# Odd mixer: shifted copies of the gated activations, SBUF to SBUF instead of over a DRAM scratch

**Trace summary.** How to read it: one execution, slowest core, us unless ns; L and a number is a source line. 1 busy time by engine, 2 the same in 40 slices (tenths; PEclk the granted TensorE clock), 3 DMA queues, 4 the chain that set the end, 5 groups by cost and what they waited for, 6 DMA issues and landing times.

```text
span 1902.1 us, 30859 instructions; the slowest of 8 cores (1884.9 to 1902.1 us)
## 1 busy us (share of the span) xinstructions
PE 1558.0 (82%) x9349; PEld 829.3 (44%) x9349; DVE 1086.0 (57%) x2255; ACT 858.3 (45%) x2154; POOL 73.0 (4%) x181
## 2 busy tenths in 40 slices
PE   2536676678999998658999977999998756799997
PEld 1323433543444443224444433666446322466643
DVE  7847348437665432287664466777353338677735
ACT  3421550437554341367554136666333246666621
POOL 2000000000000000000000000000000000000000
PEclk9868697679999998869999988999999977899999
DMA  8110121435876028404766233665905740366351
GB/s 161 28 13 1 18 43 37 80 96 86 131 119 98 1 51 186 102 1 92 132 120 137 100 106 80 116 118 101 31 1 137 176 118 1 80 119 115 57 42 57
DMA packets 58281, 156.45 MB, mean 82 GB/s; under 512 B 23931, under 2 KB 24187, under 8 KB 48681
## 3 DMA queue, kind: packets, MB, share of 16 engines
q0 software_dynamic: 17888, 93.89, 29.4%
q1 hardware_dynamic: 40233, 60.60, 14.5%
HBM read 231.82 MB, written 18.07 MB: 131 GB/s over the span
## 4 chain that ended last, share of the span: by engine, by line
PE 63%; DVE 17%; DMA 8%; issue 6%; ACT 3%; SPq 1%; DVEq 1%; ACTq 0%; POOL 0%; POOLq 0%
PE bank L976 17%; PE bank L957 16%; PE bank L952 16%; DMA gsd<-arena 3%; DMA arena<-gsd 3%; PE bank L1180 2%; PE bank L904 2%; DVE arena L1971 2%; DVE arena L816 2%; PE bank L1154 2%; PE bank L1159 2%; DVE arena L2202 1%; DVE arena L741 1%; DVE arena L739 1%; PE bank L1653 1%
## 5 line engine op out<-in xcount | busy, mean ns | idle before, releaser
L952 PE MATMUL bank<-arena 128*128 128x512 bf16 (+2 forms) x1760 | 345.8, 340 | 2.8 <-ACT arena L768 1.7
L957 PE MATMUL bank<-arena 128*128 128x512 bf16 (+2 forms) x1760 | 344.7, 339 | 2.2 <-DVE arena L1044 2.2
L976 PE MATMUL bank<-arena 128*128 128x512 bf16 (+1 forms) x1496 | 326.3, 379 | 0.0
L1052 DVE SCALAR_TENSOR_TENSOR arena<-arena 128x512 f32<-128x512 f32 (+2 forms) x220 | 141.8, 645 | 191.8 <-ACT arena L1018 190.9
L957 PEld LDWEIGHTS bank<-arena 128*128 128x128 bf16 x1760 | 172.5, 98 | 139.1 <-issue 5.4
L952 PEld LDWEIGHTS bank<-arena 128*128 128x128 bf16 x1760 | 172.2, 98 | 138.3 <-issue 5.9
L976 PEld LDWEIGHTS bank<-arena 128*128 128x128 bf16 (+1 forms) x1496 | 145.2, 97 | 173.4 <-issue 0.4
L1013 ACT COPY arena<-bank 128x512 f32<-128x512 f32 (+2 forms) x220 | 110.5, 502 | 224.3 <-PE bank L952 224.3
L792 DVE SCALAR_TENSOR_TENSOR arena<-arena,bank 128x512 f32<-128x512 f32 (+1 forms) x136 | 91.0, 686 | 189.6 <-PE bank L976 161.1
L904 PE MATMUL bank<-arena 128*128 128x512 bf16 (+1 forms) x544 | 140.4, 414 | 32.7 <-ACT arena L1209 24.2
L780 ACT ACTIVATE bank<-arena 128x512 f32<-128x512 f32 (+1 forms) x136 | 81.5, 599 | 166.6 <-DVE arena L813 106.6
(11 more groups left out here) (252 smaller groups left out, 1805.7 us busy)
## 6 DMA issues: line engine op xcount, KB each, us to landing
arena<-w_gu POOLq DMA_DIRECT2D x44, 1024.0 KB, 10.3
arena<-w_dn POOLq DMA_DIRECT2D x44, 512.0 KB, 12.7
arena<-gsd SPq DMA_DIRECT2D x48, 263.0 KB, 9.4
arena<-xp SPq DMA_DIRECT2D x16, 512.0 KB, 8.0
arena<-lngb SPq DMA_DIRECT2D x8, 1024.0 KB, 11.4
arena<-w_inc POOLq DMA_DIRECT2D x8, 1024.0 KB, 10.7
yp<-arena SPq DMA_DIRECT2D x16, 512.0 KB, 2.8
gsd<-arena SPq DMA_DIRECT2D x16, 263.5 KB, 10.3
```

The lines of the kernel that those rows point to most:

```text
L952: ins = pe.matmul(gb[:, :n], sv[:, k, j * 128:(j + 1) * 128], XB[:, k, c0:c0 + n], start=k == 0, stop=k == 7)
L957: ins = pe.matmul(ub[:, :n], sv[:, k, 256 + j * 128:256 + (j + 1) * 128], XB[:, k, c0:c0 + n], start=k == 0, stop=k == 7)
L976: ins = pe.matmul(bk, HID[:, k, c:c + n], WDN[:, k, h * 512:(h + 1) * 512], start=k == 0, stop=k == NH - 1)
L1052: dve.scalar_tensor_tensor(aa[:, :p], g[:, 1:1 + p], colP(fcw + NH + hj), aa[:, :p], ALU.mult, ALU.add).then_inc(*S.tap1(st, l, r))
```

**Timings so far.**

| | before |
|---|---|
| median of 3 runs | 1906.92 us |
| the profiled execution: its own time / span of its slowest core | 1903.65 / 1902.1 us |
| TensorE matmul busy | 1558.0 us (82%) |
| VectorE busy | 1086.0 us (57%) |
| ScalarE busy | 858.3 us (45%) |
| mean granted TensorE clock, slowest core | 0.912 |
| convolution matmuls, L1180 | 70.3 us busy, 27.0 us idle before them |
| chain that ended last: PE / DVE / DMA | 63% / 17% / 8% |

**Task.**

```python
def _odd_mixer(x, cache, w_in, conv_w, conv_b, ln_g, ln_b, w_out):
    z = x @ w_in
    g = z[..., :D_C] * jax.nn.sigmoid(z[..., D_C:])
    h, new_cache = _causal_dwconv(g, cache, conv_w, conv_b)   # K_C = 31, D_C = 1024
    h = jax.nn.silu(_layer_norm(h, ln_g, ln_b))
    return h @ w_out, new_cache
```

**Patch.** The scratch tensors `GSD` in DRAM go. Before, the queue on SyncE wrote a block of `GB` to the scratch in one transfer of 128 partitions, and read it back in four, one for each shift, each of which fills 32 partitions x 4 groups. Now it issues 16 transfers a block, straight from `GB` to `GSs`, one for each group `q` and shift `j`, of 32 partitions each. TensorE waits for the last of each group's four. VectorE, which overwrites the first four blocks of `GB` in the layer norm's sums and the last four in its variance, waited for all scratch writes ahead of the first cast; now it waits for the copies of blocks 0 to 3 there, and for those of blocks 4 to 7 ahead of the variance.

```diff
-    GSD = [nc.dram_tensor("gsd%d" % i, [128, 1056], BF16).ap() for i in range(3)]
...
                 if c0 == 0:
                     pe.wait_ge(*S.lw[st, ct])
-                    for j in range(4):
-                        pe.wait_ge(*S["gs%d%d" % (ct % 3, j)][st, ct])
+                    for q in range(4):
+                        pe.wait_ge(*S["gs%d%d" % (ct % 3, q)][st, ct, 3])
...
             if gi == 2:
-                for ct in range(8):
-                    dve.wait_ge(*S["gsd%d" % (ct % 3)][st, ct])
+                for ct in range(4):
+                    for q in range(4):
+                        dve.wait_ge(*S["gs%d%d" % (ct % 3, q)][st, ct, 3])
...
         for step in cs[len(PASSES[2]):]:
             dve_c_rb(dve, st, step)
+        for ct in range(4, 8):
+            for q in range(4):
+                dve.wait_ge(*S["gs%d%d" % (ct % 3, q)][st, ct, 3])
...
-        def write(ct):
+        def shift(ct):
             i = ct % 3
             sp.wait_ge(*S.gbh[st, ct])
             sp.wait_ge(*S.g[st, ct, tiles_of(st)[-1][2]])
             if ct >= 3:
-                for j in range(4):
-                    sp.wait_ge(*S["gs%d%d" % (i, j)][st, ct - 3])
-            sp.dma_start(out=GSD[i][:, 0:1054], in_=GB[:, ct, 0:1054]).then_inc(*S["gsd%d" % i].dma(st, ct))
-
-        def read(ct):
-            i = ct % 3
-            sp.wait_ge(*S["gsd%d" % i][st, ct])
-            if ct >= 3:
                 sp.wait_ge(*S.conv_mm[st, ct - 3, 512])
             sp.wait_ge(*S.gs_zero[st, i])
-            for j in range(4):
-                w = min(GSW, 1054 - j)
-                sp.dma_start(out=GSs[i][32 * j:32 * j + 32, :, 0:w],
-                             in_=GSD[i][:, j:j + w].rearrange("(q c) x -> c q x", c=32)
-                             ).then_inc(*S["gs%d%d" % (i, j)].dma(st, ct))
-        write(0)
+            for q in range(4):
+                for j in range(4):
+                    w = min(GSW, 1054 - j)
+                    sp.dma_start(out=GSs[i][32 * j:32 * j + 32, q, 0:w], in_=GB[32 * q:32 * q + 32, ct, j:j + w]
+                                 ).then_inc(*S["gs%d%d" % (i, q)].dma(st, ct, j))
         for ct in range(8):
-            if ct < 7:
-                write(ct + 1)
-            read(ct)
+            shift(ct)
```

**Outcome.** About level: a run takes 0.5% more time than it did.

The changed kernel took 1917.38 us (median of 20 runs) against 1908.50 us for the kernel before (median of 20): a ratio of 1.005, 95% interval 1.0036 to 1.0063, or about 9 us slower. The profiled execution of the changed kernel took 1926.68 us, 9 us above its median, so its totals are read with care.

What follows compares the result with a forecast made beforehand. TensorE was taken to bound the odd mixers except where it waits for shifted copies. Per half 7 + 11 - 4 = 14 us, twice 28, 26 after the clock: 1906.9 - 26 = 1881 us, range 1856 to 1918 us.

Steps and rivals of the forecast that it cites:

- What hung on the scratch: In the two odd mixers, VectorE's 27.2 us and TensorE's 23.9 us of waits for scratch transfers: about 51 us.
- 11 us a half: In each odd mixer, 11 us predicted back from VectorE's wait for the scratch transfers.
- The issue time: On SyncE's queue, 16 issues a block at 0.432 us, 6.9 us a block, against 2.1 us for 5 before.
- Hardly matters for the early blocks: In the odd mixers, the added issue time, 6.9 against 2.1 us a block, was to hardly matter for early blocks.
- only the copies of blocks 6 and 7 late: Copies 6 and 7, held until convolutions 3 and 4 read the buffers, issue over about 14 us; 4 us lost a half.
- 7 us a half: In each odd mixer, some 7 us predicted back from the early waits, blocks 0 to 2.
- The clock: TensorE's clock grant may fall a little as it idles less, making the gain 26 us instead of 28 us.
- The traffic: In the odd mixers, 263.5 KB of about 1,316 KB a block goes, easing DMA engines 76% and 95% busy.
- The counter-case: Fixed DMA price per small transfer or slower SBUF source: some 15 us a block, about 1935 us; slower by over 0.5%: 0.19.

**Why the prediction was wrong.**

The forecast was 1881 us, 26 us faster; the change measured 1917 us, 9 us slower (ratio 1.005, 1.0036 to 1.0063), just inside the upper end of the forecast's range (1918 us) but with the sign wrong. The main cause: SyncE issues the copies one after the other, 16 a block, at 0.72 us each: 128 of them took 92.16 us of the first mixer, with no gap over 0.35 us, and TensorE waited for them instead of for the scratch. With the same 16 transfers a block issued half by SyncE and half by ScalarE the ratio to before was 0.981, about 1871 us, and TensorE's waits for copies went from 43.7 us to 2.5 to 8.9 us; with four transfers of 128 rows a block, the same bytes from SBUF to SBUF, it took 1857.7 us (that kernel leaves out the placing by shift, so its convolutions sum other products in the same time).

- **What hung on the scratch: right in kind, its 51 us too many.** The forecast added VectorE's 27.2 us and TensorE's 23.9 us of waiting for it. What counts of VectorE's wait is how long TensorE then waited for VectorE's casts, 19.0 us as the median over the cores, and with 23.2 us for copies that is 42 us. Moving VectorE's wait alone, with the scratch kept, made the kernel 15 us faster (ratio 0.992). The forecast had 11 us a half for that, 22 us in all; the mixers gave 18 us.
- **The issue time: the step that failed.** The forecast took 16 x 0.432 us = 6.9 us a block, with the price of a read from DRAM and nothing for gaps and stalls. From SBUF to SBUF an issue took a median of 591 ns, and with the gaps and stalls 0.72 us: 11.5 us a block. Measured step by step against the kernel with only the wait moved: 16 reads a block from the scratch, at 422 ns an issue, cost 11 us by the ratios; taking them from SBUF without the scratch another 10 to 14 us, though it also saves the scratch's write. The change is the gain of 15 us less these.
- **"Hardly matters for the early blocks", and only the copies of blocks 6 and 7 late: wrong.** The forecast took each block by itself, but blocks are issued in order on one queue. Those of blocks 0 to 5 alone are 6 x 11.5 = 69 us of issuing from 702 us on; the copies of blocks 6 and 7 did not wait for their buffers at all, as their turn came later than that. In the first mixer TensorE waited 25.4 us for copies (10.2 us before, each on the slowest core). The forecast counted 7 us a half as saved there, and 4 us as lost on the last two blocks.
- **The clock: the sign was wrong.** The forecast took off 2 us for a clock grant that may fall as TensorE idles less. The grant was higher where TensorE idled less: from 728 to 764 us TensorE was busy for 27.73 us of 36 at a grant of 0.91 in the changed kernel, and for 35.47 us at 1.00 with four transfers a block; the same convolution matmuls took a mean of 440 and 386 ns.
- **The traffic: right, and of no use.** SyncE's queue moved 56.29 MB instead of 60.60 MB. The DMA share in the stretch from 728 to 764 us fell from 0.76 to 0.61, which is not that alone: the engines were starved by the queue in front of them. With two queues all transfers of a core moved up to 195 GB/s in the same stretch, with one 128.
- **The counter-case: near the truth, with the wrong place.** It named a fixed price of each small transfer in the DMA engines, or a slower source in SBUF, with 15 us a block and 1935 us in all. A block took 11.5 us, and the price is paid in the issuing queue and not in the DMA engines: from 774 us on every copy landed 2.0 to 2.8 us after its issue, and TensorE waited 14.0 us there.

TensorE's waits, one row each, for the kernel after in 680 to 830 us (us in total, times, longest):

```profile
PE bank L1179 <- DMA arena<-arena: 25.4, 4, 7.6
...
PE bank L700 <- DMA arena<-arena: 0.2, 1, 0.2
```

The Trainium skill, "DMA: Bandwidth & Descriptors", section "Issuing engines are not separate DMA queues", says that transfers started from several engines run on the same 16 DMA engines, and that starting them from more than one only saves the sequencer's time for it, "which is usually small relative to the DMA itself". The traces agree with the first, as the single transfers took no less from two queues (landing in a median of 4.3 and 5.0 us against 2.5 us). Of a single transfer the issue was the smaller part here too, 0.6 us against 2.5 us to landing. But transfers overlap and issues on one queue don't: with 0.72 us an issue and 65.8 KB a transfer, the sequencer's time was what set the pace, and sharing it between two queues was worth some 45 us.

**What stays open.** The mixers account for 4 to 5 of the 9 us (258.4 to 263.4 and 262.0 us). The rest lies between them. There SyncE stores small results of the second half's first FFN, first in two transfers of single elements and then, behind them on the same queue, in rows, and ScalarE waits for a staging buffer that one of these stores still reads. On one core, the row of that wait in the kernel after (start us, us, what, idle before and what ended it):

```profile
1386.62 0.84 ACT L641 COPY arena<-bank 16x512 f32<-16x512 f32 x2 [18.63 <-DMA cfs<-arena]
```

and in the kernel before:

```profile
1371.21 0.84 ACT L642 COPY arena<-bank 16x512 f32<-16x512 f32 x2 [7.85 <-DMA cfs<-arena]
```

The stretch of these stores took a median of 47.2 us over the cores before, 59.5 and 53.9 us in two traces of the change, 50.6 us with only the wait moved, 53.5 us with 16 reads from the scratch, 54.9 us with four transfers and 49.7 us with two queues. It is the same work in all, and two traces of the same kernel differ by 5.6 us. It follows neither the missing scratch (53.5 us with the scratch in place) nor the number of transfers in the mixers (54.9 us with four a block, 49.7 us with 16 from two queues). With one or two traces a kernel, how much of the 9 us is due to it stays open.

**What to carry to other kernels.**

Count transfers per queue as a resource of its own: number x issue time against the time in which they are needed, in order and for all blocks together, with the issue time of the same source and target (a median of 0.42 us from DRAM to SBUF, 0.6 us from SBUF to SBUF here, whether for 32 or 128 rows, and 0.72 us with gaps and stalls). Replacing two long hops by one short hop can lose if the one is cut in more pieces than its queue can issue in time; a second queue gave back 45 us with the same pieces. And a change that moves a wait and replaces transfers is two changes: the wait alone was worth 15 us here without the rest.

**What the runs showed of the hardware.**

- The issue of a transfer on SyncE's queue took about as long for 32 rows of 2.1 KB as for 128, by the median: 422 and 432 ns from DRAM to SBUF, 591 and 608 ns from SBUF to SBUF. SBUF as the source is not dear by itself, as the scratch's write of 128 rows, from SBUF to DRAM, took 338 ns. None of these runs shows why the way from SBUF to SBUF is dearer.
- With one queue issuing copies of 65.8 KB, all transfers of the core came to 128 GB/s from 728 to 764 us, at a DMA share of 0.61; with two queues to 195 GB/s at 0.88. The 128 GB/s are no ceiling of one queue: with four transfers a block of 263 KB it was 179 GB/s.
- TensorE's granted clock went with its waits: 0.91 from 728 to 764 us where it was busy for 27.73 us of 36, and 1.00 where it was busy for 35.47 us.
- ScalarE issued 64 such transfers a mixer at 617 ns each, and the mixers still became 36 us shorter than before (222.0 against 258.4 us). They stayed 19 us longer than with four transfers a block (203.1 us); how much of that is ScalarE's time for issuing was not measured by itself.
